# The inverse root of three norms as one GpSimd power instead of eighteen VectorE instructions

## The chip, the cores and the metric

The kernel runs on all 8 cores of one Trainium2 chip. Its time is the device time of the slowest core, in microseconds (us). Every core computes 256 of the 2048 tokens; nothing is exchanged between cores.

The engines in the profile: PE is TensorE (PEld its weight loads), DVE is VectorE, ACT is ScalarE, POOL is GpSimd, SP is SyncE, which issues the DMA transfers.

## What is computed

One decoder layer and a final norm, in fp32. Three RMS norms matter here: that of the gated u, that of h2 (the input of the second sub-layer) and that of the output.

```python
def rmsnorm(x, g):
    xf = x.astype(jnp.float32)
    y = xf * lax.rsqrt(jnp.mean(xf * xf, axis=-1, keepdims=True) + EPS)
    return (y * g.astype(jnp.float32)).astype(x.dtype)
...
    g_out = rmsnorm(u * sv.reshape(bsz, s, D_GM), gm_out_g)
    return jnp.concatenate([y, g_out], axis=-1) @ w_out
...
        x = x + g1 * hybrid_mixer(h, ...)
        h = rmsnorm(x, norm2_g[l]) * (1 + sc2) + sh2
        x = x + g2 * conv_gated_ffn(h, ...)
    return rmsnorm(x, final_g)
```

## The kernel before

Activations lie with the 1024 features on the partitions, as 8 columns of 128 features, and the core's 258 tokens along the free axis (256 and two more for the convolution). Every matrix product is done as three fp32r products, high part by high part, low by high, high by low (`three`, line 1492), so each weight unit of 128x2048 is split after its DMA: ScalarE writes the high part (`high_s`, line 561), VectorE or GpSimd subtracts it for the low part (`low_s`, line 1027 on VectorE; `low_w`, line 508 on GpSimd). GpSimd does this until the last of the input projection's units, VectorE afterwards. The order on every engine is the order in which the program is written; semaphores hold the engines together.

The three norms are built alike. ScalarE squares the columns, VectorE adds most of the squares up (`add_square`, line 1222), TensorE multiplies what is left by a matrix of ones (`norm_sum`, line 1746), so that each partition of a PSUM bank holds the sum over all features. Then VectorE's `rstd_halves` makes the inverse root `rst` in two halves of 128 and 130 tokens, step by step alternately: mean and epsilon (line 849), a first guess from the bits of the number (line 830), and seven polishing steps (lines 832 to 841). The steps of one half wait for each other; the other half's step lies between.

What follows each root:

- gated u (line 1405): VectorE scales 8 columns of `u_sb` (line 1408), ScalarE makes their high parts (line 769) and casts a weight unit after the fourth and the eighth, VectorE makes the low parts (`low_gm`, line 1249). TensorE runs the output projection's first half on y meanwhile and then takes `gm_hi` and `gm_lo` column by column.
- h2 (line 1431): VectorE scales 8 columns (line 1434) and makes their low parts (line 1254). TensorE starts the 22 tiles of the up projection before h2 is there: the first three (`UP_EARLY`) take the unnormalised `t_hi` and `t_lo`, and VectorE scales their results afterwards (`early_up`, lines 1209 to 1214). Each tile then passes ScalarE (tap, line 798), VectorE (lines 1456 and 1458), ScalarE (SiLU, line 802), VectorE (product with the value half, line 1461) and the split into high and low (lines 787 and 1441). A tile's PSUM banks are used again three tiles later, so TensorE waits for the rescaled or gated product of the tile that had them.
- output (line 1478): VectorE scales six columns (line 1482), GpSimd the columns 6 and 7 (line 539), and SyncE stores them in four groups (line 449).

```python
def rstd_halves(sums, count):
    rstd([tuple(x[:, c] for x in (sums, ms, rt, rst)) for c in (slice(0, P), slice(P, OT))], count)
...
            dve.wait_ge(s_mm, KD + 9)
            rstd_halves(bank[5], D)
            for n in range(KD):
                if n not in FIN_GPSIMD:
                    dve.wait_ge(fs_ok, n + 1)
                    V.tensor_tensor(x2[:, n, :], x2[:, n, :], rst[:, 0:OT], ALU.mult).then_inc(fin_ok, 1)
```

Of the kernel before, what the change touches and what calls it, by code (L numbers as in the profile page):

```python
# [18 lines left out]
ALU, ACT = mybir.AluOpType, mybir.ActivationFunctionType  # L19

NCORES = 8
P = 128
D, SEQ = 1024, 2048
KD = D // P
NH, HD = 16, 64
# [3 lines left out]
EPS = 1e-6  # L29
PT = SEQ // NCORES  # L30
OT = PT + 2
# [105 lines left out]
def build_program():  # L137
# [18 lines left out]
    with ctx:  # L156
        place = [nc.sbuf_base + 31 & ~31]

        def area(size):
            at = place[0]  # L160
            place[0] += size + 31 & ~31
            return at

        def at_(name, shape, dt, at):
            return nc.alloc_sbuf_tensor_at(name, shape, dt, offset=at)

        def new(name, shape, dt=F32):
            n = 4
            for s in shape[1:]:
                n *= s  # L170
            return at_(name, shape, dt, area(n))
# [5 lines left out]
        c_act, up_shift = new("c_act", [P, KD]), new("up_shift", [P, 2 * UP_EARLY])  # L177
        dt_b, dt_e, dt_s, dt_q, dt_p, dt_t, da = (new(n, [P, 3, NH]) for n in
                                                  ("dt_b", "dt_e", "dt_s", "dt_q", "dt_p", "dt_t", "da"))
        later = new("later_da", [P, NH])  # L180
        sdec, wgt = new("sdec", [P, 2, NH]), new("wgt", [P, 2, NH])
        csum = new("csum", [P, 7, NH])
        ms, rt = new("ms", [P, OW]), new("rt", [P, OW])
        ms2, rt2 = new("ms2", [P, OT]), new("rt2", [P, OT])
        rst, rst2 = new("rst", [P, OW]), new("rst2", [P, OW])
# [66 lines left out]
        hl_at = ((xs_at, xs_at + 4 * KD * OW), (hb[0], hb[0] + 4 * U), (wx_at + 8 * U, wx_at + 12 * U))  # L252
        hl_at += ((odd_at, xd_at),)
        w_hi = [at_(f"w_hi{n}", [P, U], F32R, a) for n, (a, _) in enumerate(hl_at)]
        w_lo = [at_(f"w_lo{n}", [P, U], F32R, a) for n, (_, a) in enumerate(hl_at)]

        bank = [None] * 8
# [19 lines left out]
        def sem(name):  # L277
            return ctx.enter_context(nc.semaphore(name))
# [27 lines left out]
        y_ok, gm_in, x2_in, ws_ok, v_ok, g_ok = (sem(n) for n in ("y_ok", "gm_in", "x2_in", "ws_ok", "v_ok", "g_ok"))  # L306

        s_ok, sa_ok, s_mm = sem("s_ok"), sem("sa_ok"), sem("s_mm")
        yn_ok, yhi_ok, ylo_ok = sem("yn_ok"), sem("yhi_ok"), sem("ylo_ok")
        gn_ok, ghi_ok, glo_ok = sem("gn_ok"), sem("ghi_ok"), sem("glo_ok")  # L310
        out_mm, x2_ok, h2n_ok, h2hi_ok, h2lo_ok = (sem(n) for n in ("out_mm", "x2_ok", "h2n_ok", "h2hi_ok", "h2lo_ok"))
# [3 lines left out]
        dn_mm, dn_ok, fs_ok, fin_ok, fin_g, out_st = (sem(n) for n in ("dn_mm", "dn_ok", "fs_ok", "fin_ok", "fin_g", "out_st"))  # L315
# [137 lines left out]
        def _(pool):  # L453
            G = nc.gpsimd
# [2 lines left out]
            G.memset(ident[:], 0.0).then_inc(const_ok, 1)  # L457
            G.memset(wdt[:, 2 * KD * NH:].bitcast(F32), 0.0).then_inc(const_ok, 1)
            G.memset(dt_cols[:, OT:], 0.0).then_inc(const_ok, 1)
            pool.wait_ge(const_ok, 6)  # L460

            G.affine_select(out=tri[:], in_=tri[:], compare_op=ALU.is_ge, fill=0.0, base=0, pattern=[[1, P]],
# [38 lines left out]
            def low_w(m):  # L501
                n = W_UNIT[m]
                size = unit_len(n)
                hi, lo = split_slot(m)
                pool.wait_ge(w_hi_ok, m + 1)
                for c in range(0, size, LOW_PIECE):
                    part = slice(c, min(c + LOW_PIECE, size))
                    ins = G.tensor_tensor(lo[:, part], raw[:, n % RAW, part], hi[:, part].bitcast(F32), ALU.subtract)  # L508
                ins.then_inc(w_lo_ok[0], 1)
# [23 lines left out]
            for s in range(N_STREAM):  # L533
                if N_RES + s not in ON_VECTOR:
                    low_w(N_RES + s)
            pool.wait_ge(fin_ok, 1)
            for k in FIN_GPSIMD:
                pool.wait_ge(fs_ok, k + 1)
                G.tensor_tensor(x2[:, k, :], x2[:, k, :], rst[:, 0:OT], ALU.mult).then_inc(fin_g, 1)  # L539
# [277 lines left out]
        def _(dve):  # L817
            V = nc.vector
# [8 lines left out]
            def rsqrt_step(n, m, t, y):  # L827

                if n == 1:
                    return V.tensor_scalar(y.bitcast(I32), m.bitcast(I32), -0.5, SEED, ALU.mult, ALU.add)  # L830
                if n in (2, 6):
                    return V.tensor_tensor(t, y, y, ALU.mult)
                if n == 3:
                    return V.tensor_tensor(t, t, m, ALU.mult)
                if n == 4:
                    return V.scalar_tensor_tensor(out=t, in0=t, scalar=CUBIC_B, in1=t, op0=ALU.add, op1=ALU.mult)
                if n == 5:
                    return V.scalar_tensor_tensor(out=y, in0=t, scalar=CUBIC_C, in1=y, op0=ALU.add, op1=ALU.mult)
                if n == 7:
                    return V.scalar_tensor_tensor(out=t, in0=t, scalar=-0.5, in1=m, op0=ALU.mult, op1=ALU.mult)  # L840
                return V.scalar_tensor_tensor(out=y, in0=t, scalar=1.5, in1=y, op0=ALU.add, op1=ALU.mult)  # L841

            def rstd(parts, count):

                done = [0] * len(parts)
                for n in range(RSTD_STEPS):
                    for p, (sums, m, t, y) in enumerate(parts):
                        if n == 0:
                            ins = V.tensor_scalar(m, sums, 1.0 / count, EPS, ALU.mult, ALU.add)
                        else:  # L850
                            dve.wait_ge(dve_step, done[p])
                            ins = rsqrt_step(n, m, t, y)
                        ins.then_inc(dve_step, 1)
                        steps[0] += 1
                        done[p] = steps[0]
                dve.wait_ge(dve_step, steps[0])

            def rstd_halves(sums, count):

                rstd([tuple(x[:, c] for x in (sums, ms, rt, rst)) for c in (slice(0, P), slice(P, OT))], count)  # L860

            RSTD_STEPS = 9

# [538 lines left out]
            low_s(S_OUT + 3)  # L1402
            low_s(S_OUT + 4)
            dve.wait_ge(s_mm, KD + 3)
            rstd_halves(bank[7], D)
            for k in range(KD + 2):
                if k < KD:
                    V.tensor_tensor(u_sb[:, k, :], u_sb[:, k, :], rst[:, 0:OT], ALU.mult).then_inc(gn_ok, 1)
# [19 lines left out]
                    low_s(LOW_BESIDE_X2[n])  # L1428
            low_t(KD - 1)
            dve.wait_ge(s_mm, KD + 6)  # L1430
            rstd_halves(bank[0], D)
            for k in range(KD + 2):
                if k < KD:
                    V.scalar_tensor_tensor(out=u_sb[:, k, :], in0=x2[:, k, :], scalar=mod(M_SC2, k), in1=rst[:, 0:OT],
# [34 lines left out]
            for n in range(KD):  # L1469
# [5 lines left out]
                    add_square(3, n - 1)  # L1475
                low_s(S_DOWN + 5 + 2 * n)
            dve.wait_ge(s_mm, KD + 9)
            rstd_halves(bank[5], D)
            for n in range(KD):
                if n not in FIN_GPSIMD:  # L1480
                    dve.wait_ge(fs_ok, n + 1)
# [3 lines left out]
        def _(pe):  # L1485
# [173 lines left out]
            def cumulative():  # L1659
                pe.wait_ge(da_ok, R + 1)  # L1660
                pe.wait_ge(mod_ok, 3)
                for c, (_, t) in enumerate(CHUNKS):
                    ins = T.matmul(b_sum[0:t, c, :], tri[0:t, 0:t], da[0:t, c, :], start=True, stop=True)
                for c in range(2):
                    T.matmul(b_sum[:, 3 + c, :], strict[:], da[:, c, :], start=True, stop=True)
                    ins = T.matmul(b_sum[:, 5 + c, :], ones[:], da[:, c, :], start=True, stop=True)
                ins.then_inc(csum_mm, 1)
# [314 lines left out]
```

## Time and profile before

| | us |
|---|---|
| median of 3 runs | 798.15 (797.9 to 799.53) |
| the profiled execution's own time | 794.49 |
| span of its slowest core, first to last instruction | 793.1 |
| TensorE busy | 728.4 (92%) |
| VectorE busy | 556.5 (70%) |
| ScalarE busy | 402.2 (51%) |
| GpSimd busy | 231.2 (29%) |

The profile is of one execution, on the slowest of its cores; times in it count from the span's start. A row of a timeline gives start, duration, engine, line, operation, what is written and read, shapes and a count; in brackets behind it how long the engine had been idle and what ended that. The granted clock (PEclk) is the share of its full 2.4 GHz that TensorE was given.

### The profile page before, as it was taken

Reading aid. Unit: us, or ns where it says so; the run is one execution under the profiler, and the core shown is the slowest. Engines: PE = TensorE matmul, PEld = TensorE weight load, DVE = VectorE, ACT = ScalarE, POOL = GpSimd, SP = SyncE. Lnnn points to the kernel's source line nnn. Section 1 sums busy time; section 2 is a strip of 40 time slices with the busy share of each in tenths; the row PEclk is TensorE's granted clock in tenths of the full one; section 3 lists DMA queues with packets and bytes.
Section 4 is the critical chain, followed back from the end, with each engine's and each line's share of the span. In section 5 each row is a group of like instructions: output and inputs, shape, how many; then the busy total and the mean of one; then the engine's idle time right before and its main releaser. Section 6 shows DMA issues by size and latency. Waiting matters only on the chain.

```text
span 793.1 us, 16270 instructions; the slowest of 8 cores (785.2 to 793.1 us)
## 1 busy us (share of the span) xinstructions
PE 728.4 (92%) x5449; PEld 673.0 (85%) x5449; DVE 556.5 (70%) x1137; ACT 402.2 (51%) x623; POOL 231.2 (29%) x221
## 2 busy tenths in 40 slices
PE   3896799999999999999999999979999999999992
PEld 1456689998889989899979888969999899999992
DVE  2556876879786588887656865887887876655533
ACT  2237638483757465555473634444455655545430
POOL 0023644454544345425133765730000000000000
PEclk9898889999999999999999999989999999999997
DMA  8953131604030413124131145424634564536503
GB/s 221 337 196 108 54 90 72 209 7 161 1 109 1 161 54 107 55 108 159 55 107 54 54 159 131 190 107 159 213 107 160 206 219 160 179 115 184 180 36 53
DMA packets 23168, 99.98 MB, mean 126 GB/s; under 512 B 1968, under 2 KB 11440, under 8 KB 13744
## 3 DMA queue, kind: packets, MB, share of 16 engines
q1 hardware_dynamic: 23088, 98.95, 37.7%
q8 instruction: 46, 0.75, 0.4%
q14 instruction: 34, 0.28, 0.1%
HBM read 97.89 MB, written 1.06 MB: 125 GB/s over the span
## 4 chain that ended last, share of the span: by engine, by line
PE 68%; DVE 15%; issue 8%; ACT 4%; POOL 2%; DMA 1%; DVEq 1%; ACTq 0%; SPq 0%; POOLq 0%
PE banks L1492 49%; PE bank L1492 3%; PE banks L1655 2%; DVE acc L1041 2%; PE banks L1629 2%; DVE adasum L1019 2%; PE banks L1581 2%; POOL x_sq L476 1%; DMA ada_raw<-ada_first 1%; PE bank L1543 1%; DVE w_lo L1027 1%; PE banks L1690 1%; DVE z_sb L1387 1%; PE banks L1713 1%; DVE y_lo L1244 1%
## 5 line engine op out<-in xcount | busy, mean ns | idle before, releaser
L1492 PE MATMUL banks<-h_hi,wx_hi 128*128 128x260 f32 (+1 forms) x640 | 195.6, 306 | 7.9 <-DVE wx_lo L1027 6.4
L1492 PE MATMUL banks<-h_hi,wx_lo 128*128 128x260 f32 (+1 forms) x640 | 184.8, 289 | 0.0
L1492 PE MATMUL banks<-h_lo,wx_hi 128*128 128x260 f32 (+1 forms) x640 | 184.6, 288 | 0.0
L1041 DVE SCALAR_TENSOR_TENSOR acc<-banks,vecs_sb,acc 128x256 f32<-128x256 f32 (+1 forms) x246 | 117.6, 478 | 61.1 <-ACT acc L625 50.3
L1492 PE MATMUL banks<-h_hi,w_hi 128*128 128x258 f32 (+1 forms) x512 | 150.0, 293 | 2.8 <-DVE acc L1461 1.9
L1492 PE MATMUL banks<-h_hi,w_lo 128*128 128x258 f32 (+1 forms) x512 | 145.5, 284 | 0.0
L1492 PE MATMUL banks<-h_lo,w_hi 128*128 128x258 f32 (+1 forms) x512 | 145.5, 284 | 0.0
L1492 PEld LDWEIGHTS banks<-h_hi,wx_hi 128*128 128x128 f32 x640 | 124.1, 194 | 11.9 <-issue 11.3
L1492 PEld LDWEIGHTS banks<-h_lo,wx_hi 128*128 128x128 f32 x640 | 124.5, 195 | 2.3 <-issue 2.2
L1492 PEld LDWEIGHTS banks<-h_hi,wx_lo 128*128 128x128 f32 x640 | 124.2, 194 | 0.0
L561 ACT ACTIVATE w_hi<-raw 128x2048 fp32r<-128x2048 f32 (+1 forms) x59 | 104.0, 1763 | 36.1 <-PE banks L1492 25.7
L508 POOL TENSOR_TENSOR w_lo<-raw,w_hi 128x512 fp32r<-128x512 f32 x60 | 89.4, 1520 | 85.2 <-ACT w_hi L561 85.2
L1027 DVE TENSOR_TENSOR w_lo<-raw,w_hi 128x2048 fp32r<-128x2048 f32 (+1 forms) x44 | 89.8, 2044 | 18.3 <-ACT w_hi L561 18.3
L1492 PEld LDWEIGHTS banks<-h_hi,w_hi 128*128 128x128 f32 x512 | 97.4, 190 | 6.0 <-issue 5.6
L1492 PEld LDWEIGHTS banks<-h_lo,w_hi 128*128 128x128 f32 x512 | 97.7, 191 | 1.5 <-issue 1.4
L1492 PEld LDWEIGHTS banks<-h_hi,w_lo 128*128 128x128 f32 x512 | 97.6, 191 | 0.0
L625 ACT ACTIVATE acc<-banks,vecs_sb 128x256 f32<-128x256 f32 (+1 forms) x82 | 45.7, 558 | 78.9 <-PE banks L1492 78.7
L539 POOL TENSOR_TENSOR x<-x,rst 128x258 f32<-128x258 f32 x2 | 1.5, 776 | 257.9 <-DVE x L1482 257.9
L494 POOL TENSOR_TENSOR h_lo<-x_raw,h_hi 128x260 fp32r<-128x260 f32 (+1 forms) x56 | 49.3, 886 | 67.7 <-ACT x_raw L590 67.7
L485 POOL TENSOR_TENSOR x_raw<-x_raw,rst 128x520 f32<-128x520 f32 (+1 forms) x28 | 34.0, 1245 | 73.9 <-DVE rst L841 73.9
L636 ACT ACTIVATE xT<-acc 128x256 f32<-128x256 f32 (+1 forms) x78 | 32.3, 415 | 23.0 <-DVE acc L1041 22.6
L1019 DVE SCALAR_TENSOR_TENSOR adasum<-raw,c_act,adasum 128x1024 f32<-128x1024 f32 x28 | 42.6, 1521 | 0.1
(318 smaller groups left out, 1509.7 us busy)
## 6 DMA issues: line engine op xcount, KB each, us to landing
raw<-units SPq DMA_DIRECT2D x64, 1024.0 KB, 5.1
raw<-units SPq DMA_DIRECT2D x16, 704.0 KB, 4.1
ada_raw<-ada_first SPq DMA_DIRECT2D x8, 1024.0 KB, 20.0
x_raw<-x_pre SPq DMA_DIRECT2D x7, 1040.0 KB, 9.8
x_raw<-x_own SPq DMA_DIRECT2D x1, 1048.0 KB, 7.8
x<-x_own SPq DMA_DIRECT2D x1, 1032.0 KB, 12.7
out<-x SPq DMA_DIRECT2D x4, 258.0 KB, 6.0
wsT<-ws_t SPq DMA_DIRECT2D x1, 512.0 KB, 4.7
```

Source lines behind the costliest of these rows:

```text
L485: G.tensor_tensor(x, x, rst[:, 0:w].unsqueeze(1).broadcast_to([P, KD // XN_PARTS, w]), ALU.mult).then_inc(xn_ok, 1)
L494: G.tensor_tensor(lo[:, k, 0:w], x_raw[r % 2][:, k, 0:w], hi[:, k, 0:w].bitcast(F32), ALU.subtract).then_inc(hlo_ok, 1)
L508: ins = G.tensor_tensor(lo[:, part], raw[:, n % RAW, part], hi[:, part].bitcast(F32), ALU.subtract)
L561: A.activation(hi[:, 0:size], raw[:, n % RAW, 0:size], ACT.Copy).then_inc(w_hi_ok, 1)
L625: A.activation(acc[:, q % 4, 0:t], bank[q % 3][:, HALO:HALO + t], ACT.Identity, bias=vec("cb", j), scale=vec("cw", 36 + j)).then_inc(tap_o ...
L636: A.activation(dst, acc[:, q % 4, 0:t], ACT.Silu).then_inc(silu_ok, 1)
L1019: V.scalar_tensor_tensor(out=part, in0=new_rows, scalar=c_act[:, k:k + 1], in1=part, op0=ALU.mult, op1=ALU.add).then_inc(ada_ok, 1)
L1027: ins = V.tensor_tensor(lo[:, c], raw[:, n % RAW, c], hi[:, c].bitcast(F32), ALU.subtract)
L1041: ins = V.scalar_tensor_tensor(out=a[:, 0:t], in0=bank[q % 3][:, lo:lo + t], scalar=vec("cw", 12 * (2 - back) + j), in1=a[:, 0:t], op0=ALU ...
L1492: ins = T.matmul(out, w, a, start=first and n == 0, stop=last and n == 2)
L1581: T.matmul(b_row[c % 2], c_act[:, k:k + 1], unit[:, k, :], start=k == ADA0_SUMMED, stop=False)
L1629: ins = T.transpose(b[:, c * P:(c + 1) * P], src[:, c * P:(c + 1) * P], ident[:])
```

## The change

The norms of the gated u, of h2 and of the output no longer call `rstd_halves`. VectorE computes mean and epsilon for all 258 tokens in one instruction and signals GpSimd; GpSimd raises `ms` to a constant column of -0.5 (`minus_half`) in one instruction and signals back; VectorE waits and goes on. GpSimd's own two output columns wait for the third root in place of VectorE's first output column. The other norms keep their steps.

```diff
@@
-        later = new("later_da", [P, NH])
+        later, minus_half = new("later_da", [P, NH]), new("minus_half", [P, 1])
@@
+        mean_ok, root_ok, half_ok = sem("mean_ok"), sem("root_ok"), sem("half_ok")
@@ gpsimd
+            G.memset(minus_half[:], -0.5).then_inc(half_ok, 1)
@@ gpsimd
-            pool.wait_ge(fin_ok, 1)
+            pool.wait_ge(half_ok, 1)
+            for norm in range(1, 4):
+                pool.wait_ge(mean_ok, norm)
+                G.tensor_tensor(rst[:, 0:OT], ms[:, 0:OT], minus_half[:].broadcast_to([P, OT]), ALU.pow
+                                ).then_inc(root_ok, 1)
+            pool.wait_ge(root_ok, 3)
             for k in FIN_GPSIMD:
                 pool.wait_ge(fs_ok, k + 1)
                 G.tensor_tensor(x2[:, k, :], x2[:, k, :], rst[:, 0:OT], ALU.mult).then_inc(fin_g, 1)
@@ vector
-            def rstd_halves(sums, count):
-
-                rstd([tuple(x[:, c] for x in (sums, ms, rt, rst)) for c in (slice(0, P), slice(P, OT))], count)
+            def rstd_by_gpsimd(norm, sums, count):
+
+                V.tensor_scalar(ms[:, 0:OT], sums[:, 0:OT], 1.0 / count, EPS, ALU.mult, ALU.add).then_inc(mean_ok, 1)
+                dve.wait_ge(root_ok, norm)
@@ vector, gated u
-            rstd_halves(bank[7], D)
+            rstd_by_gpsimd(1, bank[7], D)
@@ vector, h2
-            rstd_halves(bank[0], D)
+            rstd_by_gpsimd(2, bank[0], D)
@@ vector, output
-            rstd_halves(bank[5], D)
+            rstd_by_gpsimd(3, bank[5], D)
```

On VectorE, the end of h2's root before: the last 11 of its 18 steps and the first scaled column (`x_116` is the residual, `dve_step` counts VectorE's own steps).

```order
L834 TENSOR_TENSOR rt<-rt,ms 128x130 [waits dve_step]
L836 SCALAR_TENSOR_TENSOR rt<-rt 128x128 [waits dve_step]
L836 SCALAR_TENSOR_TENSOR rt<-rt 128x130 [waits dve_step]
L838 SCALAR_TENSOR_TENSOR rst<-rt,rst 128x128 [waits dve_step]
L838 SCALAR_TENSOR_TENSOR rst<-rt,rst 128x130 [waits dve_step]
L832 TENSOR_TENSOR rt<-rst 128x128 [waits dve_step]
L832 TENSOR_TENSOR rt<-rst 128x130 [waits dve_step]
L840 SCALAR_TENSOR_TENSOR rt<-rt,ms 128x128 [waits dve_step]
L840 SCALAR_TENSOR_TENSOR rt<-rt,ms 128x130 [waits dve_step]
L841 SCALAR_TENSOR_TENSOR rst<-rt,rst 128x128 [waits dve_step]
L841 SCALAR_TENSOR_TENSOR rst<-rt,rst 128x130 [waits dve_step]
L1434 SCALAR_TENSOR_TENSOR u_sb<-x_116,mods,rst 128x258 [waits dve_step]
```

The same place with the change, from the last low part ahead of the mean on (the lines are those of the changed kernel, 8 further on here).

```order
L1208 SCALAR_TENSOR_TENSOR t_lo<-x_117,mods,t_hi 128x258 [waits thi_ok] x2
L867 TENSOR_SCALAR ms<-banks 128x258 [waits s_mm]
L1442 SCALAR_TENSOR_TENSOR u_sb<-x_117,mods,rst 128x258 [waits root_ok]
L1442 SCALAR_TENSOR_TENSOR u_sb<-x_117,mods,rst 128x258 x2
L1262 SCALAR_TENSOR_TENSOR h_lo<-u_sb,mods,h_hi 128x258 [waits h2hi_ok]
```

One instruction stands between the low parts and the scaled columns, and the wait is now for another engine. On GpSimd, the end of the program before:

```order
L508 TENSOR_TENSOR w_lo_139<-raw,w_hi_135 128x512 [waits w_hi_ok]
L508 TENSOR_TENSOR w_lo_139<-raw,w_hi_135 128x512 x3
L539 TENSOR_TENSOR x_116<-x_116,rst 128x258 [waits fin_ok,fs_ok]
L539 TENSOR_TENSOR x_116<-x_116,rst 128x258 [waits fs_ok]
L156 UNCONDITIONAL_BRANCH
```

and with the change, where the three powers (line 541) lie between the last weight split and the two output columns:

```order
L510 TENSOR_TENSOR w_lo_140<-raw,w_hi_136 128x512 [waits w_hi_ok]
L510 TENSOR_TENSOR w_lo_140<-raw,w_hi_136 128x512 x3
L541 TENSOR_TENSOR rst<-ms,minus_half 128x258 [waits half_ok,mean_ok]
L541 TENSOR_TENSOR rst<-ms,minus_half 128x258 [waits mean_ok] x2
L546 TENSOR_TENSOR x_117<-x_117,rst 128x258 [waits root_ok,fs_ok]
L546 TENSOR_TENSOR x_117<-x_117,rst 128x258 [waits fs_ok]
```

Nothing else on GpSimd moves, apart from the constant at the start.

## Rows read from the trace of the kernel before

**Rows 1.** Page: busy time of TensorE, and GpSimd's busy tenths in 40 slices.
```profile
PE 728.4 (92%) x5449; PEld 673.0 (85%) x5449; DVE 556.5 (70%) x1137; ACT 402.2 (51%) x623; POOL 231.2 (29%) x221
...
POOL 0023644454544345425133765730000000000000
```

**Rows 2.** Timeline, output norm: start us, us, engine, line, what [idle before].
```profile
778.82 0.49 DVE L849 TENSOR_SCALAR ms<-banks 128x128 f32<-128x128 f32 x2 [1.49 <-PE banks L1746]
...
782.66 3.10 DVE L1482 TENSOR_TENSOR x<-x,rst 128x258 f32<-128x258 f32 x6 [0.17 <-DVE rst L841]
...
783.30 1.51 POOL L539 TENSOR_TENSOR x<-x,rst 128x258 f32<-128x258 f32 x2 [257.95 <-DVE x L1482]
```

**Rows 3.** Timeline of VectorE, norm of h2.
```profile
583.06 0.49 DVE L849 TENSOR_SCALAR ms<-banks 128x128 f32<-128x128 f32 x2 [0.62 <-PE banks L1746]
...
586.84 1.28 DVE L1434 SCALAR_TENSOR_TENSOR u_sb<-x,mods,rst 128x258 f32<-128x258 f32 x3
```

**Rows 4.** Chain that ended last, behind h2's norm: start us, us, what.
```profile
610.26 0.37 DVE u_sb L1214
...
618.43 0.43 DVE acc L1461
...
619.00 102.17 PE banks L1492 x834
```

**Rows 5.** Who waited for whom, TensorE from 500 on: total us, times, longest.
```profile
PE banks L1492 <- DVE acc L1461: 1.9, 1, 1.9
PE banks L1492 <- DVE u_sb L1214: 0.8, 1, 0.8
```

**Rows 6.** TensorE by stretch: stretch us, sum, busy (instructions), granted clock, DMA share, GB/s.
```profile
610.00:612.00 2.00, 1.19 (x10) 1.00 0.58 188
...
618.00:620.00 2.00, 1.00 (x7) 0.89 0.94 295
620.00:622.00 2.00, 2.00 (x11) 0.50 0.54 221
622.00:624.00 2.00, 2.00 (x15) 0.76 0.58 197
```

**Rows 7.** Timeline of VectorE and of ScalarE, norm of the gated u.
```profile
542.41 0.48 DVE L849 TENSOR_SCALAR ms<-bank 128x128 f32<-128x128 f32 x2
...
546.17 1.10 DVE L1408 TENSOR_TENSOR u_sb<-u_sb,rst 128x258 f32<-128x258 f32 x3
...
554.18 1.28 DVE L1249 SCALAR_TENSOR_TENSOR gm_lo<-u_sb,vecs_sb,gm_hi 128x258 fp32r<-128x258 f32 x3
...
551.03 1.91 ACT L561 ACTIVATE w_hi<-raw 128x2048 fp32r<-128x2048 f32 x1 [1.92 <-PE banks L1492]
```

**Rows 8.** Chain that ended last, output projection: last y tile, then the u tiles.
```profile
553.82 2.90 PE bank L1492 x24
556.72 20.24 PE banks L1492 x168
```

**Rows 9.** Groups by form: xcount | busy us, mean ns | idle before, releaser.
```profile
L849 DVE TENSOR_SCALAR ms<-banks 128x258 f32<-128x258 f32 x2 | 0.8, 422 | 3.3 <-PE banks L1738 3.3
...
L476 POOL TENSOR_TENSOR x_sq<-x_sq 128x520 f32<-128x520 f32 x18 | 26.0, 1458 | 6.2 <-ACT x_sq L578 5.3
...
L476 POOL TENSOR_TENSOR x_sq<-x_sq 128x260 f32<-128x260 f32 x6 | 5.5, 912 | 0.9
...
L517 POOL TENSOR_SCALAR h_hi<-h_hi,mask 128x4 fp32r<-128x4 f32 x8 | 2.9, 366 | 52.5 <-DVE h_lo L1004 52.5
...
L499 POOL TENSOR_SCALAR h_hi<-h_hi,mask 128x32 fp32r<-128x32 f32 x7 | 2.6, 367 | 1.2 <-POOL h_lo L494 1.2
L539 POOL TENSOR_TENSOR x<-x,rst 128x258 f32<-128x258 f32 x2 | 1.5, 776 | 257.9 <-DVE x L1482 257.9
```

**Rows 10.** Instructions that read `rst`: count, ns least/median/most, first and last start.
```profile
L1482 DVE TENSOR_TENSOR x<-x,rst x6: 413/426/964, 782.7 to 785.4; 128x258 f32<-128x258 f32 x6
```

## The prediction

> **What bounds the kernel now.** I read the busy times first, then the timeline of each of the three norms, then who waited for whom, and last the granted clock around the waits. TensorE is busy 92% of the span, and GpSimd has nothing left in the last third [rows 1]. So a shorter root helps only where TensorE, or the end of the run, waits for it, and GpSimd is free to take it.
>
> The **third norm** (the output) is bare. The last column sum is read at 778.82 and the first scaled column starts at 782.66 [rows 2]: 3.84 us in which no other engine has anything to do, and all that follows (six products, the stores) hangs behind it.
>
> The **second norm** (h2) looks hidden, because TensorE goes on with the first up-projection tiles, but it is not. Its root runs from 583.06 to 586.84, 3.78 us [rows 3]. Behind it, VectorE and ScalarE pass the work to and fro without a gap in the chain of waits: the rescaling of the third early tile at 610.26, the gated product of tile 3 at 618.43, and only at 619.00 TensorE [rows 4]. TensorE waits for exactly these two, 0.8 us for the rescaling and 1.9 us for the product [rows 5]; nothing in the chain between waits for TensorE. So until TensorE's waits are used up, what this root gains or loses arrives at 619.00, and from there TensorE runs without a wait to the last norm. The second wait costs more than itself: the clock stayed at 1.00 through the first, 0.8 us; after the second it is 0.89, 0.50 and 0.76 in the three stretches of 2 us that follow [rows 6], 0.50 being the lower level, 1.2 of 2.4 GHz. With TensorE busy for 1.0, 2 and 2 us of them, 0.1 + 1.0 + 0.5 = 1.6 us of work are lost.
>
> The **first norm** (gated u) is hidden. Its root takes 542.41 to 546.17, 3.76 us, and the last low part of the normalised u ends at 555.46 [rows 7]; TensorE starts on it at 556.72 and needs the eighth only 7 x 0.36 us later, at 559.25 (24 products in 2.90 us are 0.36 per three) [rows 8]. That leaves 3.8 us. ScalarE's cast of a weight at 551.03, between the fourth and fifth column, waited 1.92 us for TensorE [rows 7] and gives that much more: a root up to 5.7 us later costs nothing, and an earlier one gains nothing.
>
> **The change, part by part.** In each norm 18 VectorE instructions (nine steps in two halves) become one VectorE instruction for the mean and epsilon over all 258 tokens and one GpSimd power of 258, with two handovers.
>
> *Removed and kept*: 3.84 us at the output, 3.78 at h2. The new mean is 0.42 us (the same line, whole width) [rows 9]. The handover to GpSimd: the first product of 0.41 us from 782.66 ended about 783.07, and GpSimd, which waited for it, started at 783.30 [rows 2, 10]: 0.22 us. The way back I put at the 0.17 us that VectorE waited for its own root [rows 2]; no row has GpSimd releasing VectorE. So 0.81 us stays, and the power breaks even at 3.84 - 0.81 = 3.03 us for the output, 2.97 for h2 and 2.95 for u.
>
> *The power itself* has no row. The lower end is GpSimd's multiply of the same shape, 0.78 us [rows 9]. For the rest I use GpSimd's price of a pass over the data: its sums of 520 and of 260 elements take 1.458 and 0.912 us, so 260 more cost 0.546, 258 cost 0.54, and a fixed 0.37 is left, which is also what its 32-element scaling takes [rows 9]. A power must at least do a logarithm, a product and an exponential. If it is as much arithmetic as the eight steps that it replaces, at the price of a pass each, it takes 0.37 + 8 x 0.54 = 4.7 us; if logarithm and exponential are each that much, 16 passes, 9.0 us. The ends are 0.78 and 9.0 us, a factor of 11. I take 4.7: the multiply is the nearest row by form, but it does one operation, and the removed steps are the only rows that show what an inverse root at this precision takes; a pass from memory is dearer than one kept in registers, a general power is more work than a polished root, and I let the two cancel.
>
> The Trainium skill (GPSIMD Engine Reference, Elementwise — side-by-side cycle accounting) says that GpSimd code with three or more operations per element runs at roughly three operations a cycle of 1.2 GHz. By that the 13 arithmetic operations in the eight steps would be, as an estimate, 258 x 13 / 3 / 1.2 GHz = 0.93 us, and the sum would be a gain of about 4 us. The same section puts data-dependent branching at about 12 cycles per element, an estimate of 2.6 us for 258, which alone would use up the gain. No row here shows either.
>
> *Output*: 4.69 - 3.03 = **+1.7 us**, all on the path. *h2*: 4.69 - 2.97 = **+1.7 us** at 619.00: TensorE's first wait grows from 0.8 to 2.5 us, and the second stays 1.9, because its tile was delayed by as much. Should the clock fall in the first instead of the second, up to 1.6 us come back, lying under the second wait; I don't count on it. *u*: 4.69 - 2.95 = 1.7 us later, under the 5.7 us of cover: **0**. If that cover were gone, each microsecond beyond it would delay the output projection by the same.
>
> *What waits behind the new waits.* On VectorE, behind the wait for the root: the scaled columns and their low parts in the first two norms, counted above; at the output the six products. On GpSimd, behind its wait for the mean: the three powers and its own two output products, nothing else. Its weight casts end before 526, and it was idle 257.9 us until 783.30 [rows 2], so no power queues behind other work. These two products used to wait for VectorE's first one and now start with it. They already cost VectorE something: one of its six products took 0.96 us against a median of 0.43 [rows 10]. Starting together changes which is held up, not how many; between 0 and the 0.64 us by which GpSimd moves ahead either way, I take **0**. *Added at the start*: one small constant set on GpSimd, before it waits 52.5 us for VectorE [rows 9]: **0**.
>
> Sum: 1.7 + 1.7 = **+3.4 us** on the profiled execution, 794.49 to 797.9. That execution was 3.7 us under the median of the runs, 798.15, so the forecast for the median is **801.5 us**, 0.4% slower. A difference of 0.2%, 1.6 us, is about what a measurement of this kernel can tell from none.
>
> **Rivals.**
> *Faster: the arithmetic hides under the operand reads.* The power takes what a single pass takes, 0.37 + 0.54 = 0.91 us. For it: GpSimd's multiply is long for one operation, so there may be room beside the reads. Against it: each pass in the rows does one operation only, so none shows that more come free. Then the output gains 3.03 - 0.91 = 2.1; at h2 2.1 arrive at 619.00, the first wait vanishes, the second shrinks to about 0.6, shorter than the 0.8 that left the clock alone, so the 1.6 us come back too. Together -5.8: **792.3 us**; with a power of 2 us, without the clock, about 796. The Trainium skill's three operations a cycle (GPSIMD Engine Reference, Elementwise — side-by-side cycle accounting) would lead here.
> *No change: the power costs what the steps cost.* Around 3 us, that is five passes (0.37 + 5 x 0.54 = 3.1), both places move by 0.1 us: **798.2 us**. For it: keeping values in registers saves passes; against it: it needs two effects to meet. It also reaches my band from about 2.5 to 3.8 us of power.
> *Much slower: a long software power.* At 16 passes, 9.0 us, output and h2 lose 6.0 each, and u is 6.1 late, 0.4 beyond its cover: +12.4, **810.6 us**. At 24 passes (13.3 us) u is exposed as well: 10.3 + 10.3 + 4.7, 823 us. For it: general powers handle signs, zeros and precision; against it: no row of GpSimd shows anything so slow per element.
>
> **How the numbers follow.** Slower is the forecast and its heavy tail together: power of 3.9 to 9 us, chance 0.40 (800 to 811 us, the forecast's own range), and over 9 us, 0.13. No change 0.17. Faster 0.30. The range reaches from 792.5, close to the single-pass end, to 815, a power of some 10.5 us (7.5 + 7.5 + 1.8); some 0.06 is left below and 0.1 above.
>
> **What would show it.** Right: the power reads 4 to 6 us in all three places, VectorE's wait before the first scaled column is as long, TensorE's first wait in the up projection is 2 to 3 us, the first norm delays no TensorE product, and the gap between the last mean and the first output product is 5 to 6 us. Wrong: a power under 2.5 us, with TensorE's two waits shrinking and the clock at 1.00 after 619; or a power over 9 us, with TensorE waiting for the normalised u.

## The result and the profile after

The changed kernel takes **907.26 us** (906.64 to 908.73), the kernel before, run beside it, 798.46 us (797.9 to 799.53). The ratio is 1.1364, with an interval of 1.1344 to 1.1383: 13.6% slower, and 92 us above the upper end of the predicted range. In some executions of several kernels some cores have a mean granted clock 0.03 or more lower than the others and take 10 us or more longer, among them all executions of the kernel before in the last round of experiments, so where a few us matter below, the median span of the cores without this (the undisturbed cores) stands beside the ratio.

The page of the profiled execution (907.51 us, span 906.2 us on core 4), first busy times, then tenths of 40 slices, then the costliest group (count, busy us, mean ns, idle before):

```profile
PE 737.1 (81%) x5449; PEld 681.0 (75%) x5449; DVE 549.1 (61%) x1086; ACT 401.9 (44%) x623; POOL 355.1 (39%) x225
...
PE   4887699999999999999999975099029999999700
...
POOL 0123743545443532441566629905920000000197
...
L541 POOL TENSOR_TENSOR rst<-ms,minus_half 128x258 f32<-128x258 f32 x3 | 124.5, 41512 | 246.2 <-DVE ms L867 246.2
```

TensorE's row now has two holes and an end that it lacked before, and GpSimd's row is full where TensorE's is empty. GpSimd's busy time rose from 231.2 to 355.1 us [rows 1], 123.9, and three instructions account for 124.5: one power takes **41.5 us**. The timeline of GpSimd (start us, us, engine, line, what, idle before):

```profile
545.70 41.53 POOL L541 TENSOR_TENSOR rst<-ms,minus_half 128x258 f32<-128x258 f32 x1 [17.84 <-DVE ms L867]
621.31 41.51 POOL L541 TENSOR_TENSOR rst<-ms,minus_half 128x258 f32<-128x258 f32 x1 [34.09 <-DVE ms L867]
857.05 41.50 POOL L541 TENSOR_TENSOR rst<-ms,minus_half 128x258 f32<-128x258 f32 x1 [194.23 <-DVE ms L867]
898.75 1.76 POOL L546 TENSOR_TENSOR x<-x,rst 128x258 f32<-128x258 f32 x2 [0.20 <-POOL rst L541]
```

Each power starts as soon as its mean is there (the idle time before it is ended by the mean, L867); none queues behind other work of GpSimd. The chain that ended last, from the first power on (start us, us, what):

```profile
545.12 0.44 DVE ms L867
545.70 41.54 POOL rst L541
...
587.33 0.44 DVE u_sb L1416
...
588.01 4.47 PE bank L1500 x24
592.48 21.98 PE banks L1500 x168
...
620.74 0.44 DVE ms L867
...
621.31 41.52 POOL rst L541
...
662.93 1.15 DVE u_sb L1442 x3
...
694.51 0.43 DVE acc L1469
...
695.08 103.76 PE banks L1500 x834
...
856.48 0.44 DVE ms L867
...
857.05 41.51 POOL rst L541
```

All three powers stand in the chain in full. VectorE's six output products behind the third one, in its timeline:

```profile
898.72 3.09 DVE L1490 TENSOR_TENSOR x<-x,rst 128x258 f32<-128x258 f32 x6 [41.81 <-POOL rst L541]
```

Who waited for whom, of TensorE, then of VectorE (total us, times, longest):

```profile
PE banks L1500 <- DVE w_lo L1035: 37.4, 1, 37.4
PE bank L1500 <- DVE u_sb L1416: 30.9, 1, 30.9
...
PE banks L1500 <- DVE acc L1469: 1.7, 1, 1.7
```
```profile
DVE x L1490 <- POOL rst L541: 41.8, 1, 41.8
DVE u_sb L1416 <- POOL rst L541: 41.8, 1, 41.8
DVE u_sb L1442 <- POOL rst L541: 41.8, 1, 41.8
```

TensorE's first wait in the up projection grew from 0.8 us [rows 5] to 37.4, and the second stayed about as it was (1.9 became 1.7). The wait of 30.9 us for the normalised u is new. TensorE by stretch around these waits (us, busy of PE, PEld, DVE, ACT and POOL, granted clock, DMA share, GB/s):

```profile
560.00:586.00 26.00, 0.00 (x0) 0.00 (x0) 0.00 (x0) 0.00 (x0) 26.00 (x1) 0.51 0.00 0
586.00:590.00 4.00, 1.99 (x9) 2.02 (x10) 2.58 (x8) 1.88 (x5) 1.23 (x1) 0.50 0.00 0
```

From 560 to 586 GpSimd alone works, and the clock has fallen to its lower level (0.51 on the mean of that stretch, 0.50 in the next, 1.2 of 2.4 GHz). TensorE restarts at it: the 24 products that took 2.90 us [rows 8] take 4.47, so 1.57 us more are lost.

**Where the 109 us lie**, between the same points of both traces:

- *h2*: from the mean to the tile after TensorE's second wait it was 619.00 - 583.06 = 35.94 us [rows 3, 4]; it is 695.08 - 620.74 = 74.34, 38.40 more. The root itself (mean to the first scaled column) went from 3.78 to 662.93 - 620.74 = 42.19, 38.41 more. All of it arrives.
- *Output*: from the mean to the first scaled column 898.72 - 856.48 = 42.24 instead of 3.84 [rows 2], 38.40 more.
- *Gated u*: a wait of 30.88 us and 1.57 us of clock, 32.5.

That is 109.3; the medians differ by 108.8. How near the two are is partly chance, for the two profiled executions are 113.0 us apart (907.51 - 794.49), and outside these three places they differ, too: the first of the three means came 2.7 us later (545.12 instead of 542.41 [rows 7]), the 834 products behind h2 took 103.76 instead of 102.17 us [rows 4], with the clock at 0.81 for part of them, and the span ended 7.4 us after the first scaled output column instead of 10.4, a stretch that lies between 7.9 and 12.6 us on the cores of the kernel before.

The clock also read 0.81 through the output projection of this execution, where 168 products took 21.98 instead of 20.24 us [rows 8]. In the run with fewer partitions, below, with the same waits, four of the eight cores read 1.00 in that stage, so these 1.7 us are not the change's. On those four cores it is 75.14 to 75.29 us from the mean of the gated u to that of h2, against 583.06 - 542.41 = 40.65 before [rows 3, 7]: the gated u costs 34.5 us there, 1.4 more than a wait of 31.5 and 1.6 of clock. The run with the power at the gated u alone, below, shows part of these 1.4 us.

### The profile page after: what moved, and what is told of

Same layout as the page of the kernel before. It is cut to its first block, busy times and chain, and to the rows that moved or that the text cites. A ratio compares the mean times of both kernels' runs of the same rounds, so it can differ in the third digit from the quotient of the medians.

```text
span 906.2 us, 16179 instructions; the slowest of 8 cores (899.4 to 906.2 us)
## 1 busy us (share of the span) xinstructions
PE 737.1 (81%) x5449; PEld 681.0 (75%) x5449; DVE 549.1 (61%) x1086; ACT 401.9 (44%) x623; POOL 355.1 (39%) x225
## 4 chain that ended last, share of the span: by engine, by line
PE 57%; POOL 15%; DVE 14%; issue 7%; ACT 4%; DMA 1%; DVEq 1%; ACTq 0%; SPq 0%; POOLq 0%
PE banks L1500 41%; POOL rst L541 14%; PE bank L1500 3%; DVE acc L1049 2%; PE banks L1663 2%; DVE adasum L1027 1%; PE banks L1589 1%; PE banks L1637 1%; POOL x_sq L478 1%; DMA ada_raw<-ada_first 1%; PE bank L1551 1%; DVE z_sb L1395 1%; DVE w_lo L1035 1%; PE banks L1698 1%; PE banks L1721 1%
## 5 line engine op out<-in xcount | busy, mean ns | idle before, releaser
L541 POOL TENSOR_TENSOR rst<-ms,minus_half 128x258 f32<-128x258 f32 x3 | 124.5, 41512 | 246.2 <-DVE ms L867 246.2
L1500 PE MATMUL banks<-h_hi,w_hi 128*128 128x258 f32 (+1 forms) x512 | 152.0, 297 | 39.1 <-DVE w_lo L1035 37.4
L1500 PE MATMUL banks<-h_hi,w_lo 128*128 128x258 f32 (+1 forms) x512 | 147.5, 288 | 0.0
L1500 PEld LDWEIGHTS banks<-h_hi,w_hi 128*128 128x128 f32 x512 | 100.4, 196 | 42.3 <-issue 42.0
L1035 DVE TENSOR_TENSOR w_lo<-raw,w_hi 128x2048 fp32r<-128x2048 f32 (+1 forms) x44 | 89.8, 2045 | 20.2 <-ACT w_hi L568 20.2
L1500 PEld LDWEIGHTS banks<-h_lo,w_hi 128*128 128x128 f32 x512 | 100.6, 196 | 1.5 <-issue 1.4
L1500 PEld LDWEIGHTS banks<-h_hi,w_lo 128*128 128x128 f32 x512 | 100.3, 196 | 0.0
```

What stands on the lines that cost most here:

```text
L541: G.tensor_tensor(rst[:, 0:OT], ms[:, 0:OT], minus_half[:].broadcast_to([P, OT]), ALU.pow).then_inc(root_ok, 1)
L1035: ins = V.tensor_tensor(lo[:, c], raw[:, n % RAW, c], hi[:, c].bitcast(F32), ALU.subtract)
L1500: ins = T.matmul(out, w, a, start=first and n == 0, stop=last and n == 2)
```

## The experiments

### What the power costs by itself

**The same instruction as a product.** If GpSimd's instruction, its place or its handovers are dear, they stay so with any operation.

```diff
-                G.tensor_tensor(rst[:, 0:OT], ms[:, 0:OT], minus_half[:].broadcast_to([P, OT]), ALU.pow
+                G.tensor_tensor(rst[:, 0:OT], ms[:, 0:OT], minus_half[:].broadcast_to([P, OT]), ALU.mult
```

> The changed kernel with one word altered: GpSimd multiplies the mean by -0.5 where it raised it to -0.5, so the three roots are wrong values of the same shape, at the same places and with the same handovers. Theory A (all of the loss is the price of the power, and the rest of the prediction's sum holds): GpSimd's instruction takes about 0.8 to 0.9 us, the mean and the handovers 0.7 to 0.8, so output and h2 each gain 3.8 - 0.8 - 0.8 = 2.1 to 2.3 us, the drop of the clock after the up projection's second wait goes, and the time is 5 to 6 us below the kernel before, some 792.5 us. Rival B (handing the root over to GpSimd costs much by itself: waking the idle engine, waiting for it on VectorE): the time is at or above the kernel before, with VectorE waiting several us for an instruction that is itself short.

Three rounds gave 792.05 us against 803.25, ratio 0.9891 with an interval of 0.9729 to 1.0053, which reaches across 1. So it ran again, in five rounds:

> The changed kernel with the power turned into a product by the same operand (so no inverse root is computed), once more, because three rounds left its ratio unclear (0.973 to 1.005). Theory: a root of 1.3 us in place of 3.8 takes 2.5 us off at each of the two bare places, with 0.8 to 1.6 us of clock: 5 to 6.5 us faster, 0.7 to 0.8%. Rival: the handover to GpSimd and back costs elsewhere what it gives here; then within 2 us of the kernel before.

Now the ratio is 0.9890 (0.9829 to 0.9952), and the median span of the undisturbed cores is 784.0 us against 789.9 of the kernel before (first run: 784.0 against 790.5). Norm of h2 in the second run, GpSimd's row, then VectorE's:

```profile
580.02 0.62 POOL L541 TENSOR_TENSOR rst<-ms,minus_half 128x258 f32<-128x258 f32 x1 [40.02 <-DVE ms L867]
```
```profile
579.45 0.43 DVE L867 TENSOR_SCALAR ms<-banks 128x258 f32<-128x258 f32 x1 [0.62 <-PE banks L1754]
...
580.75 1.28 DVE L1442 SCALAR_TENSOR_TENSOR u_sb<-x,mods,rst 128x258 f32<-128x258 f32 x3 [0.87 <-POOL rst L541]
```

The instruction takes 0.62 us, and the whole "root" 580.75 - 579.45 = 1.30, so 0.68 us are the mean and both handovers, as in the changed kernel (42.19 - 41.51). The place and the handovers are cheap; the operation is dear. By these medians the program gives 5.9 to 6.5 us for a root of 1.3 us. The two bare roots account for 5.0 of them (2.49 us at h2, and 3.84 - 1.36 = 2.48 at the output); the clock, further below, is the likely rest.

**Fewer tokens.** The power over 2, 66 and 130 tokens in the three norms (the others keep what `rst` held).

```diff
-            for norm in range(1, 4):
+            for norm, n in ((1, 2), (2, 66), (3, 130)):
...
-                G.tensor_tensor(rst[:, 0:OT], ms[:, 0:OT], minus_half[:].broadcast_to([P, OT]), ALU.pow
+                G.tensor_tensor(rst[:, 0:n], ms[:, 0:n], minus_half[:].broadcast_to([P, n]), ALU.pow
```

> The three powers take only the first 2, 66 and 130 of the 258 tokens (gated u, h2, output); the roots of the other tokens stay what an earlier norm left there. Theory A1 (a price per token): 41.5 us / 258 = 0.16 us for each, on a fixed 0.4: 0.7, 10.9 and 21.1 us; gated u then costs nothing, h2 about 7 and the output about 17 us more than before, together 822 to 825 us on a kernel before of 798. Rival A2 (a price per instruction, such as code fetched each time): 41.5 us in all three places and a time near 907 us.

```profile
543.33 0.73 POOL L541 TENSOR_TENSOR rst<-ms,minus_half 128x2 f32<-128x2 f32 x1 [17.59 <-DVE ms L867]
583.97 10.92 POOL L541 TENSOR_TENSOR rst<-ms,minus_half 128x66 f32<-128x66 f32 x1 [39.91 <-DVE ms L867]
800.38 21.10 POOL L541 TENSOR_TENSOR rst<-ms,minus_half 128x130 f32<-128x130 f32 x1 [205.49 <-DVE ms L867]
```

From 2 to 66 tokens it is 10.19 us, from 66 to 130 10.18: **0.159 us per token**, on a fixed 0.41. That gives 41.4 us for 258, and 41.5 was measured. The cost is one of the elements along a partition; there is no start-up to speak of. The time of this run, 841.04 us, is 16 us above what was expected. Between the norms of h2 and of the output the clock read 0.81 on every core for some 161 us, and that stretch is 14 us longer than the root alone makes it; the durations of the powers stand by themselves.

**Fewer partitions.** 1, 16 and 64 partitions instead of 128, all tokens.

```diff
+            for norm, n in ((1, 1), (2, 16), (3, 64)):
...
+                G.tensor_tensor(rst[0:n, 0:OT], ms[0:n, 0:OT], minus_half[0:n].broadcast_to([n, OT]), ALU.pow
```

> The three powers take 1, 16 and 64 of the 128 partitions (gated u, h2, output), all 258 tokens; the other partitions keep what an earlier norm left. Theory A3 (the partitions of a step are worked side by side, and a step of the power is long for all of them): 41.5 us in all three places, whatever the number of partitions, and a time near 907 us. Rival A4 (each value is worked by itself, one after the other within a group of 16 partitions): one partition takes a sixteenth, 2.6 to 3 us, 16 and 64 partitions 41.5; the time then is some 33 us below that of the change, near 875 us.

```profile
539.21 41.52 POOL L541 TENSOR_TENSOR rst<-ms,minus_half 1x258 f32<-1x258 f32 x1 [17.64 <-DVE ms L867]
614.35 41.50 POOL L541 TENSOR_TENSOR rst<-ms,minus_half 16x258 f32<-16x258 f32 x1 [33.63 <-DVE ms L867]
846.96 41.53 POOL L541 TENSOR_TENSOR rst<-ms,minus_half 64x258 f32<-64x258 f32 x1 [191.10 <-DVE ms L867]
```

One partition costs what 128 cost (run: 909.43 us). The rival that partitions are served in turn falls. All 128 rows of the mean are equal here, but computing the root on fewer of them saves nothing.

**Other exponents.** A full tile of -0.5 in place of the repeated column, then exponent 1, then exponent 0.

```diff
+            G.tensor_tensor(r, m, halves[:], ALU.pow).then_inc(root_ok, 1)
...
+            G.tensor_tensor(r, m, ones[:, 0:1].broadcast_to([P, OT]), ALU.pow).then_inc(root_ok, 1)
...
+            G.tensor_tensor(r, m, dt_cols[:, OT:OT + 1].broadcast_to([P, OT]), ALU.pow).then_inc(root_ok, 1)
```

> The powers with other exponents: for the gated u a full tile of -0.5 in place of the column that is repeated along the tokens, for h2 the exponent 1, for the output the exponent 0 (roots of h2 and output are wrong values). Theory A (the arithmetic of any power): 41.5 us in all three places, near 907 us. Rival A5 (the repeated operand is what is slow): the first place falls to a few us. Rival A6 (the price depends on the values, with a short way for plain exponents): the second and third place are shorter than the first.

```profile
541.41 41.65 POOL L542 TENSOR_TENSOR rst<-ms,halves 128x258 f32<-128x258 f32 x1 [17.99 <-DVE ms L871]
616.68 41.51 POOL L544 TENSOR_TENSOR rst<-ms,ones 128x258 f32<-128x258 f32 x1 [33.62 <-DVE ms L871]
849.30 41.50 POOL L546 TENSOR_TENSOR rst<-ms,dt_cols 128x258 f32<-128x258 f32 x1 [191.11 <-DVE ms L871]
```

None of these three exponents, nor the way the exponent is read, changes the price by more than 0.15 us (run: 911.88 us). Both rivals fall. What GpSimd does in 0.159 us for one element can't be seen in these traces.

### What each norm pays

Three kernels with the power in one norm alone, and the old nine steps in the other two. The edit for h2 (the others alike):

```diff
-            for norm in range(1, 4):
+            for norm in range(1, 2):
...
-            rstd_by_gpsimd(1, bank[7], D)
+            rstd_halves(bank[7], D)
...
-            rstd_by_gpsimd(2, bank[0], D)
+            rstd_by_gpsimd(1, bank[0], D)
...
-            rstd_by_gpsimd(3, bank[5], D)
+            rstd_halves(bank[5], D)
```

> Only the norm of the gated u takes the GpSimd power; h2 and output keep VectorE's steps. Theory: the root is 41.5 + 0.7 - 3.8 = 38.4 us later, the output projection's y half covers some 5.7 us of it, so TensorE waits about 31 us before the last y tile or the first u tile, loses about 1.5 us more to the lower clock behind it, and the kernel is 32 to 34 us slower than the kernel before. Rival: nothing covers it, or the delay of the weight splits queued behind the root on VectorE comes on top: 38 us or more.

> Only the norm of h2 takes the GpSimd power. Theory: the chain from the mean over VectorE and ScalarE to TensorE's seventh tile holds no wait for TensorE, so the whole 38.4 us arrive there, with about 1.6 us of clock more or less: 38 to 40 us slower. Rival: the three tiles on unnormalised data (17 us of TensorE) cover part of it: 20 to 35 us slower.

> Only the output norm takes the GpSimd power. Theory: nothing else is left to do, so 38.4 us slower, and the stores follow as before. Rival: GpSimd's two columns, which start at once, hold VectorE's six up, and the end comes 39 to 40 us later.

They took 836.49, 840.0 and 832.5 us, in one execution each. The median span of the undisturbed cores is 825.7, 827.5 and 829.5 us; that of the kernel before, in the same rounds, 790.7. So the gated u costs 35.0 us, h2 36.8, the output 38.8, in all 110.6: the three add up to the change, within 2 us. The 36.8 rests on four cores, and is below what was expected; from the mean of h2 to that of the output, three of these cores take 232.6 us, against 194.2 on five cores of the kernel before, and that is 38.4. TensorE's waits with the power at the gated u alone, then at h2 alone (total us, times, longest):

```profile
PE bank L1504 <- DVE u_sb L1420: 31.5, 1, 31.5
...
PE banks L1504 <- DVE acc L1473: 1.9, 1, 1.9
PE banks L1758 <- ACT acc L670: 1.2, 2, 0.8
PE banks L1504 <- DVE u_sb L1226: 0.8, 1, 0.8
```
```profile
PE banks L1504 <- DVE w_lo L1039: 37.4, 1, 37.4
...
PE banks L1504 <- DVE acc L1473: 1.9, 1, 1.9
```

Each long wait comes with its own norm, and the 0.8 us one turns into 37.4. For the gated u, 31.5 us of wait and about 1.6 of clock explain 33.1 of the 35.0, which is 1 us above what was expected. Of the other 1.9 the trace of this run shows 1.4: TensorE waits 1.2 us for ScalarE's squares ahead of the sums of h2 (L1758), where it waited 0.4 before, and the two roots that stay on VectorE take 4.13 and 4.09 us, where they took 3.78 and 3.84. Why these roots are longer was not followed.

### A short root without the power

The product showed what a short root would be worth. ScalarE can make one: a logarithm of the sums (with the division and the epsilon in it), straight from PSUM, and an exponential of minus half of it; the same inverse root, computed another way. The gated u keeps its nine steps.

```diff
+            def rstd_by_scalar(norm, sums):
...
+                A.activation(ms[:, 0:OT], sums[:, 0:OT], ACT.Ln, bias=eps_col[:], scale=1.0 / D).then_inc(ln_ok, 1)
+                act.wait_ge(ln_ok, norm - 1)
+                A.activation(rst[:, 0:OT], ms[:, 0:OT], ACT.Exp, scale=-0.5).then_inc(root_ok, 1)
...
+            table_of(ACT.Ln)
...
-            rstd_halves(bank[0], D)
+            dve.wait_ge(root_ok, 1)
...
-            rstd_halves(bank[5], D)
+            dve.wait_ge(root_ok, 2)
```

`table_of` runs the function over one column, behind the casts of the gated u and behind the last cast of the down projection's input, so that its table is loaded before a norm needs it.

> The kernel before with the roots of h2 and output on ScalarE, which is idle there: a logarithm straight from the sums' bank (scale 1/1024, bias epsilon) and an exponential of -0.5 times it, each over all 258 tokens; an early logarithm of one column asks for the table. The gated u keeps VectorE's steps. Theory: the prediction's frame holds and only the price of the root decides. ScalarE's passes of 258 take 0.42 us here, so mean to first scaled column is 1.1 to 1.4 us in place of 3.8; the output gains 2.4 to 2.7, h2 the same and up to 1.6 of clock: 5 to 7 us faster, 791.5 to 793.5 on 798.5. Rival 1: ScalarE loads a table (1.28 us in the trace) inside each root, and 2.6 to 4 us are left. Rival 2: ScalarE is late at h2 (its last cast of a weight and the high part end 0.6 us after the sums), and VectorE's queue behind loses what the root gains.

> The kernel of the run with ScalarE's logarithm and exponential once more, on the chip of the runs beside it. Theory: the two roots cost 1.1 us each again, and 5 to 7 us come off the time of the kernel before (792.2 becomes 785 to 787). Rival: the gain belonged to that chip alone; then this one shows under 2 us.

It is faster: ratio 0.9885 (0.9815 to 0.9955), and on the second chip 0.9894 (0.9842 to 0.9946); median span 784.3 against 790.7, and 784.9 against 789.9, so 6.4 and 5.0 us. ScalarE's rows in the second run, then VectorE's:

```profile
557.91 1.28 ACT L682 ACT_TABLE_LOAD   x1
...
582.20 0.48 ACT L671 ACTIVATE ms<-banks,eps_col 128x258 f32<-128x258 f32 x1 [1.15 <-PE banks L1772]
...
582.77 0.42 ACT L673 ACTIVATE rst<-ms 128x258 f32<-128x258 f32 x1
583.10 1.90 ACT L564 ACTIVATE w_hi<-raw 128x2048 fp32r<-128x2048 f32 x1
584.90 1.29 ACT L806 ACTIVATE h_hi<-u_sb,mods 128x258 fp32r<-128x258 f32 x3
...
595.56 1.28 ACT L825 ACT_TABLE_LOAD   x1 [1.02 <-DVE acc L1484]
```
```profile
583.29 1.28 DVE L1460 SCALAR_TENSOR_TENSOR u_sb<-x,mods,rst 128x258 f32<-128x258 f32 x3 [1.65 <-ACT rst L673]
```

The root takes 583.29 - 582.20 = 1.09 us, with no table load between its two functions. The Trainium skill (ScalarE: Activation LUTs, Table sets: the hidden batching unit) says that logarithm and exponential lie in one set of tables, so that one load serves both; the rows agree. SiLU, which follows, still loads its own table in the chain (L825, 1.28 us, 595.56).

So the next kernels load that table early, too, alone and with ScalarE's roots:

```diff
+            A.activation(spare[:], vecs[:, 0:1], ACT.Silu)
```

> The kernel before with one edit: one column of SiLU on ScalarE behind the high parts of h2, so that the load of SiLU's table (1.28 us, on the chain of the kernel before at 598.10 us of a span of about 793) happens while TensorE still multiplies. Theory: TensorE's second wait (1.9 us) shrinks to 0.6 to 0.7 us, so 1.3 us come off; if the clock no longer falls after it, up to 1.6 us more: 0.2 to 0.4% faster. Rival: the early load does not stay, or lands in front of something that TensorE waits for; then no change, or 1.3 us slower.

> Both edits together: the roots of h2 and the output on ScalarE, and one column of SiLU behind the high parts of h2. Theory: what the runs beside it gain each adds up, less what they share: the second wait of TensorE goes from 1.5 us to about 0.2, so about 1.3 us come off beside the kernel with ScalarE's roots alone, 6.5 to 8 us in all. Rival: the clock already stayed up with ScalarE's roots, and the wait is taken over by the next accumulation on VectorE; then no more than 0.3 us beside it.

SiLU's load alone gives a ratio of 0.9898 (0.9863 to 0.9932), but the median spans, 788.8 against 789.9, give only 1.1 us, and those count here; the median of the kernel before itself moves by 0.8 us between the rounds, so a gain of the whole program is not shown. Both edits together give 0.9849 (0.9771 to 0.9928), and 783.5 against 789.9: 6.4 us, **faster than both kernels, and by the medians the fastest version that computes the root**, 1.4 us ahead of ScalarE's roots alone. How these runs stand in the up projection, with the second run of the product beside them (all from the traces, core 0, the first row from core 4; the cores are those with a stretch under 1.00 behind the wait):

| kernel | mean of h2 to the end of TensorE's last wait, us | TensorE's waits, us | cores with a lower clock behind it |
|---|---|---|---|
| before | 35.94 | 0.8 + 1.9 | 3 of 8 |
| SiLU's table early | 34.67 | 1.9 | 6 of 8 |
| ScalarE's roots | 34.26 | 1.5 | 0 of 8 |
| product on GpSimd | 33.45 | 0.7 | 0 of 8 |
| ScalarE's roots, SiLU's table early | 32.97 | 0.2 | 0 of 8 |

SiLU's load leaves the chain with all of its 1.28 us (35.94 - 34.67 = 1.27; 34.26 - 32.97 = 1.29). Put into the kernel before, it took away the first wait and left the second at 1.9 us; the second had been expected to shrink. That the clock fell on more cores there is not shown to be the edit's doing: in the run with the power at the output alone, whose instructions are the old ones up to that norm, it fell on 7 of 8 cores behind the same two waits. The product gains 35.94 - 33.45 = 2.49 us, the 2.48 by which its root is shorter. ScalarE's root is 2.69 us shorter, but 1.68 arrive. ScalarE's rows show where the rest goes: its weight cast, which ran beside VectorE's root before, now stands behind the two functions (583.10), so the first high part of h2 starts 584.90 - 583.29 = 1.61 us after the first scaled column, where on the same core of the kernel before it was 587.89 - 587.31 = 0.58. That is 1.03 us, and the second rival of the first of these two runs has come true in part.

TensorE's clock behind the last wait, SiLU's table alone, then ScalarE's roots (stretch us, sum, busy, granted clock, DMA share, GB/s):

```profile
614.00:616.00 2.00, 1.02 (x8) 1.00 0.85 270
616.00:618.00 2.00, 2.00 (x12) 0.54 0.62 229
618.00:620.00 2.00, 2.00 (x13) 0.61 0.79 217
```
```profile
614.00:616.00 2.00, 0.94 (x8) 1.00 0.40 78
616.00:618.00 2.00, 1.54 (x13) 1.00 0.89 360
618.00:620.00 2.00, 2.00 (x19) 1.00 0.49 123
```

## Why the prediction was wrong, point by point

- **The power itself**: this step failed. It was put at 4.7 us, with 9.0 as the upper end and 13.3 in the farthest rival; it takes 41.5. The sum with 41.5 in its place, by the prediction's own formulas, is (41.5 - 2.95 - 5.7) + (41.5 - 2.97) + (41.5 - 3.03) = 109.9 us; 108.8 was measured. One term was mis-sized by a factor of 9. The rest of the sum holds at h2 and the output, where the root's 38.4 us arrive; that the whole comes out within 1.1 us is partly chance, as the gated u cost 1.6 us more than its formula gives (34.5 on the cores with the clock at 1.00) and the profiled executions differ by 113.0.
- **Why the bounds did not hold it**: they were worked out from GpSimd's passes over data for additions and products, 0.54 us for 258 tokens, times a count of arithmetic steps. The power's 0.159 us per token is 76 such passes (0.159 x 258 / 0.54). No count of the replaced steps came near it, and what GpSimd does in that time is not seen in these runs. The prediction said that no row had the operation, and then took the removed steps for a measure of an upper end.
- **The sentence from the Trainium skill**: by GPSIMD Engine Reference (Elementwise — side-by-side cycle accounting) the estimates were 0.93 us, and 2.6 us with data-dependent branching at about 12 cycles an element. The trace disagrees with both: the power took 41.5 us. At the 1.2 GHz that this page of the Trainium skill states, 0.159 us is, as an estimate, 191 cycles an element.
- **What stays beside the power**, 0.81 us: 0.68 at h2 and 0.74 at the output. Right, and a little high.
- **h2 is not hidden**: right, to 0.01 us (38.40 of 38.41). The size of the first wait was wrong with the power. What ends that wait is not what ended it before: a weight split (`low_s`, L1035), which stands behind the root on VectorE. The prediction listed the scaled columns and their low parts as what waits there, and did not name the weight splits.
- **The gated u's cover**, 5.7 us: the place was wrong, the size nearly right. TensorE's first wait is not at the u tiles but one tile earlier, at the y tile that overwrites the bank with the column sums; the program lets it start once VectorE has scaled its first column. Before, that column started at 546.17, and the tile only at 553.82 [rows 7, 8], so the cover there is about 7 us. The prediction's formula gives 41.5 - 2.95 - 5.7 = 32.9 us. That wait and clock took 32.5 is luck: the clock is not in the formula, and the wait alone was 30.9 us, or 31.5 with the clock at 1.00 ahead of it.
- **The clock**: the 1.6 us after the second wait are in the rows of core 4 [rows 6], but only three of the eight cores had them, and seven in another execution of the same instructions. The prediction read them from one core, and its rival "faster" counted them in full.
- **GpSimd's own two output products and its start constant**, priced at nothing: nothing of them is seen. The products took 1.76 us after the root, beside VectorE's six, which took 3.09 us in all, 3.10 before [rows 2].
- **The rivals**: "much slower" was the right direction by the right road (all three places exposed), at a third of the power's price and less. "Faster", 5.8 us for a root without a costly operation, is near what the product kernel did, 5.9 to 6.5, but not by the same terms: each place gained 2.5 us instead of 2.1, and the 1.6 us of clock could come back only on the cores that had lost them.

## What to carry to other kernels

One instruction is not one pass: before a chain of cheap steps is replaced by a single operation that no trace shows, measure that operation alone in its shape, since here 76 passes' worth of time lay in one opcode, and counting the steps that it replaces gave no bound. On a chain that is bare, what decides is the time from the mean to the first use; of the ways tried for the inverse root, ScalarE's logarithm and exponential (1.09 us with the table fetched early) beat VectorE's steps (3.8) and GpSimd's power (42.2). And when a wait grows long, look at what else stands behind it in the same engine's program: here the weight splits behind the root on VectorE ended TensorE's longest wait, and a weight cast behind the root on ScalarE took back 1.0 of the 2.7 us gained.

## What the runs showed of the hardware

- GpSimd's power costs 0.41 us + 0.159 us per element along a partition, from 2 to 258 elements, whether on 1, 16, 64 or 128 partitions, for the exponents -0.5, 0 and 1, from a repeated column or a full tile. A product in the same place takes 0.62 us.
- Behind TensorE's wait of 1.9 us in the up projection the clock fell on 3 of 8 cores in the kernel before, on 7 of 8 in a run with the same instructions up to there, and on 6 of 8 with SiLU's table early; behind a wait of 1.5 us in the same place it fell on none of 16 cores in two runs. What decides between cores with the same wait stays open.
- The clock also stood at 0.81, between its two levels, for whole stages in some executions: on all cores in the output projection of the changed kernel's profile, and on four of eight in the run with fewer partitions. No run here tells why.
